# A sparse-attention mixer's relative bias added by VectorE instead of by flipping matmuls

## Chip, cores and metric

One core of a Trainium2 chip runs the whole program in one launch. The metric is the time of that launch in microseconds on the device. Three runs of the kernel before took 1752.3, 1760.15 and 1762.53 us, median 1760.15.

## What is computed

Three blocks run one after the other on 256 tokens of width 1024: an mLSTM mixer with a feed-forward part, a gated-MLP mixer with a feed-forward part, and a last block whose mixer is sparse attention beside a convolution, followed by a mixture of 16384 single-row experts. The change concerns the mixer of the last block. Cut to what matters:

```python
q = rms_norm(q.reshape(B, S, 8, 64), q_norm_g)
k = rms_norm(k.reshape(B, S, 8, 64), k_norm_g)
...
score = einsum('bqhs,bqh->bqs', relu(einsum('bqhd,bsd->bqhs', qi, ki)), wi) * idx_scale
score = where(visible, score, -inf)
_, sel = top_k(score, 64)                          # 64 keys of each query
logits = einsum('bqhd,bqkhd->bqhk', q, k[sel]) * 64 ** -0.5
logits = logits + rel_bias[t5_bucket(sel - qpos)]  # one number per head and distance
y_att = (softmax(logits) @ v[sel]) @ w_att_out
y_conv = conformer_conv(glu_in, ...) @ w_conv_out  # 31 taps per channel, layer norm, silu
g = sigmoid(gates + b_gate).reshape(B, S, 2, D)
x = x + (g[:, :, 0] * y_att + g[:, :, 1] * y_conv) @ w_out
x = x + peer(rms_norm(x, ffn_norm_g), ...)         # 128 expert rows gathered per token, twice
```

## The kernel before

The program is written per engine, with semaphores between the engines, and each engine works through its own list in order. Weights come in 1 MB slots of a ring of four (`ring`); SyncE issues all of these loads in one order written out beforehand (`ORDER`, loop from L416, the load is L427, counter h), and each load waits until its slot of four loads ago has been used. Most weight products are split in three: ScalarE makes the high part of a slot (`whi`, L539), VectorE the low part (`wlo`, L1531, which also frees the slot), and TensorE multiplies (`wide` L913, `rows` L903). Products go to two blocks of PSUM in turn (`G`), transposes to two banks (`T`), and other results to `M`. Small constants are loaded by GpSimd's queue (`load`, L444), in program order with waits between them.

Early on, TensorE makes the table of relative biases (one row per head, 384 distances) with one product; VectorE copies it to `relwork` on 8 partitions (L1727), and GpSimd writes it to DRAM as 8 rows (`rel_dram`, L473). Much later GpSimd loads it back as `relH`, 128 partitions x 8 heads x 256 (L492), where partition p starts p places further on, so that the rows stand in reversed order of queries. Between the second and third projection blocks of the first mixer (a_v, a_o and the columns of the next modulation, ada1b and ada0c) the ring load h = 14 is one of the last a_v slots.

In the last mixer, TensorE makes the indexer's queries, the convolution's input (glu), and q, k and v (blocks qkv). ScalarE copies q and k to SBUF (L752); VectorE squares them (L2027), sums per head (L2028), and multiplies by the reciprocal root (L2037) and by the gain (L2038). VectorE then finds the 64 best keys per query in 8 rounds (L2051, L2052) and turns the scores into a mask. TensorE meanwhile makes gate block 0 (`gate_product`): a product of a row of ones with the gate bias (L1247) and eight weight products for each of four quarters. It transposes q and k (VectorE copies them, L1524), makes gate block 1, and the logits: per head one product of q and k (L1268) and one product with a flipping matrix, which adds `relH` in the right order (L1271). VectorE adds the mask out of PSUM (L2079, L2087), takes the maximum (L2060), and after ScalarE's exponentials (L765) normalizes (L2067); TensorE transposes the probabilities, VectorE copies them (L2073), and TensorE multiplies by the values (L1296). Query tile 0 has 128 keys and goes through all of this first; tile 1 has 256 keys and its logits come in two halves of four heads through the same `M`. Gate blocks 2 and 3 lie between these steps; ScalarE takes each gate block through a sigmoid (L758). The convolution's taps (L1999) are VectorE's filler between all steps. Behind the mixer stand the output product, the experts' scores, and then the gathers of expert rows by GpSimd (L517).

Of the kernel before, what the change touches and what calls it, by code (L numbers as in the profile page):

```python
# [175 lines left out]
def build(nc, A, out):  # L176
    with ExitStack() as ctx:
# [92 lines left out]
        qgain, kgain = tiny(AH), tiny(AH)  # L270
# [63 lines left out]
        qsq = carve(arena, 8960, (TT, 512))  # L334
# [35 lines left out]
        rel_dram = nc.dram_tensor("rel_rows", (H, RELS), F32, kind="Internal").ap()  # L370
# [37 lines left out]
        def par(vals):  # L408

            return vals.rearrange("p (j b) n -> p b j n", b=2)  # L410


        @block.sync
        def _(sp):
            sp.dma_start(ccol, A["c"]).then_inc(sem("l_c"), 16)
            for h, (name, j) in enumerate(ORDER):  # L416
                if h - RING in PAIRED:
                    sp.wait_ge(raw_free[(h + 1) % RING], (h - 3) // RING + 1)
                    sp.sem_inc(raw_free[h % RING], 1)
                if name in COLUMNS and RAW[name, j - j % 2] % RING == RING - 1:  # L420
                    j = j + 1 - 2 * (j % 2)
                if h >= RING:
                    sp.wait_ge(raw_free[h % RING], h // RING)
                dst = ring[:, h % RING, :]
                if name in LONG or name in WIDE:
                    dst = dst.rearrange("p (h n) -> p h n", h=2)
                sp.dma_start(dst, slot_source(A["wpack"], name, j)).then_inc(raw_full[h % RING], 16)  # L427
                if h == 2:
                    sp.dma_start(xs[:, :, :], A["x"].rearrange("(t p) d -> p t d", p=P)).then_inc(sem("x_loaded"), 16)
                if h == 3:  # L430
                    for s in range(4):
                        sp.dma_start(front[:, s, :], slot_source(A["wpack"], "ada0z", s)).then_inc(sem(f"front{s // 2}"), 16)
            for t in range(TT):
                for nb in range(2):
                    n = slice(nb * 512, (nb + 1) * 512)
                    sp.wait_ge(sem("out_done"), 2 * t + nb + 1)
                    sp.dma_start(out[t * P:(t + 1) * P, n], xs[:, t, n]).then_inc(sem("stored"), 16)
            sp.wait_ge(sem("stored"), 64)
# [3 lines left out]
        def _(pool):  # L442
# [19 lines left out]
            for dst, name in ((qgain, "q_norm_g"), (kgain, "k_norm_g")):  # L462
                load(dst, A[name].partition_broadcast(P), "l_small")
# [8 lines left out]
            pool.wait_ge(m_free, SPARE0["rel"] + 1)  # L472
            pool.dma_start(rel_dram, relwork[0:H, :]).then_inc(sem("rel_out"), 16)  # L473
            pool.wait_ge(sem("rel_out"), 16)
# [17 lines left out]
            load(relH, bass.AP(rel_dram.tensor, 0, [[1, P], [RELS, H], [1, TOK]]), "l_relh")  # L492
# [3 lines left out]
            load(bgrow[0:1, :], A["b_gate"].unsqueeze(0), "l_bgate")  # L496
# [27 lines left out]
        def _(act):  # L524
# [165 lines left out]
            act.wait_ge(sem("l_small"), 80)  # L690
# [51 lines left out]
            for n, dst in enumerate((qtok, ktok, vatt)):  # L742
                if n < 2:
                    split("qkv", n + 1)
                else:
                    for a in range(2):
                        act.wait_ge(sem("qss"), a + 1)
                        nc.scalar.activation(qroot[:, a, :, :], qss[:, a, :, :], ACT.Sqrt, bias=epsc,
                                             scale=1.0 / AH).then_inc(sem("qroot"), 1)
                    act.wait_ge(sem("glu_done"), 1)  # L750
                b = block_done(act, "qkv", n)
                nc.scalar.activation(dst, G[:, b % 2, :, :], ACT.Copy).then_inc(g_free[b % 2], 1)  # L752
                if n == 0:
                    rectify(2)

            def gate_sigmoid(nb):
                b = block_done(act, "gates", nb)
                nc.scalar.activation(gates[:, :, nb * 512:(nb + 1) * 512], G[:, b % 2, :, :],  # L758
                                     ACT.Sigmoid).then_inc(g_free[b % 2], 1)
# [130 lines left out]
        def _(pe):  # L890
# [345 lines left out]
            pe.wait_ge(sem("l_bgate"), 16)  # L1236

            def gate_product(nb):

                b = BLOCK0["gates"] + nb  # L1240
                block_free(b)
                for half in range(2):
                    h, c0 = RAW["gates", 2 * nb + half], 512 * nb + 256 * half
                    w = raw(h)
                    for t in range(TT):
                        dst = G[:, b % 2, t, 256 * half:256 * (half + 1)]
                        nc.tensor.matmul(dst, ones[0:1, :], bgrow[0:1, c0:c0 + 256], start=True, stop=False)  # L1247
                        ins = product(dst, lambda k: hT[:, k, t * P:(t + 1) * P], lambda k: w[:, k, :], False)
                    ins.then_inc(raw_free[h % RING], 1)
# [9 lines left out]
            pe.wait_ge(sem("l_relh"), 16)  # L1259

            def logits(i, t, h0, nh):
                spare("logit", i)
                keys = P * (t + 1)
                for h in range(h0, h0 + nh):
# [3 lines left out]
                    nc.tensor.matmul(dst, q2T[r, h // 2, t * P:(t + 1) * P], k2T[r, h // 2, 0:keys],  # L1268
                                     start=True, stop=False)

                    ins = nc.tensor.matmul(dst, flip, relH[:, h, P - P * t:P - P * t + keys], start=False, stop=True)  # L1271
# [225 lines left out]
        def _(dve):  # L1497
# [525 lines left out]
            for a, (src, gain) in enumerate(((qtok, qgain), (ktok, kgain))):  # L2023
                read_out(dve, "qkv", a)
                if a == 1:
                    conv(0, 6, 12)
                link(V.tensor_tensor(qsq, src, src, ALU.mult))  # L2027
                V.tensor_reduce(qss[:, a, :, :], qsq.rearrange("p t (h d) -> p t h d", h=H), AX_X, ALU.add).then_inc(sem("qss"), 1)  # L2028
                dve.wait_ge(sem("qss"), a + 1)
            dve.wait_ge(sem("l_small"), 80)  # L2030
            for a, (src, gain) in enumerate(((qtok, qgain), (ktok, kgain))):
# [5 lines left out]
                link(V.tensor_tensor(v, v, bcast(qrec[:, a, :, :].rearrange("p t h -> p (t h)"), 2, AH), ALU.mult))  # L2037
                V.tensor_tensor(v, v, bcast(gain, 1, TT * H), ALU.mult).then_inc(sem("qk_normed"), 1)  # L2038
# [17 lines left out]
            copies("qT", [q2T[:, 2 * g:2 * g + 2, :].rearrange("p c n -> p (c n)") for g in range(2)])  # L2056
# [18 lines left out]

            conv(0, 12, TAPS)
            conv(2, 0, 4)
            spare_done("logit")
            spare_read(V.tensor_tensor(par(logit[:, :, 0:P]), MP, bcast(bcast(score[:, 0, 0:P], 1, 4), 1, 2), ALU.add), "logit")  # L2079
            softmax(0)  # L2080
            conv(2, 4, 9)
            normalise(0)
            conv(2, 9, 17)
            probabilities(0)
            for r in range(2):
                spare_done("logit", 1 + r)
                spare_read(V.tensor_tensor(par(logit[:, 4 * r:4 * r + 4, :]), M[:, :, :].rearrange("p b (j n) -> p b j n", n=TOK),  # L2087
                                           bcast(bcast(score[:, 1, :], 1, 2), 1, 2), ALU.add), "logit", 1 + r)
# [5 lines left out]
            conv(2, 25, TAPS)  # L2094
            probabilities(1)
# [318 lines left out]
```

## Time and profile before

| what | value |
|---|---|
| median of three runs | 1760.15 us |
| profiled execution, its time | 1761.47 us |
| profiled execution, its span | 1759.5 us |
| busy: TensorE, VectorE, ScalarE, GpSimd | 1562.8, 1063.1, 512.4, 506.0 us |
| mean granted TensorE clock | 0.974 of 2.4 GHz |
| DMA over the whole span | 486.8 MB, 277 GB/s |

Times in rows are microseconds from the span's start. A line of a timeline gives start, duration, engine, source line, operation, what it writes and reads, how many instructions are merged into it, and in brackets how long the engine had stood before it and what ended that. A line of a stretch gives its bounds, its length, the busy time and count of instructions of TensorE, its weight loads, VectorE, ScalarE and GpSimd in this order, then the granted clock of TensorE as a share of 2.4 GHz, the DMA engines' busy share and GB/s. SPq is SyncE's queue of DMA issues.

### The profile page before, as it was taken

Reading aid. Unit: us, or ns where it says so; the run is one execution under the profiler, and the core shown is the slowest. Engines: PE = TensorE matmul, PEld = TensorE weight load, DVE = VectorE, ACT = ScalarE, POOL = GpSimd, SP = SyncE. Lnnn points to the kernel's source line nnn. Section 1 sums busy time; section 2 is a strip of 40 time slices with the busy share of each in tenths; the row PEclk is TensorE's granted clock in tenths of the full one; section 3 lists DMA queues with packets and bytes.
Section 4 is the critical chain, followed back from the end, with each engine's and each line's share of the span. In section 5 each row is a group of like instructions: output and inputs, shape, how many; then the busy total and the mean of one; then the engine's idle time right before and its main releaser. Section 6 shows DMA issues by size and latency. Waiting matters only on the chain. (4 is left out here: it accounts for less than half of the span.)

```text
span 1759.5 us, 19981 instructions
## 1 busy us (share of the span) xinstructions
PE 1562.8 (89%) x7959; PEld 1101.9 (63%) x7959; DVE 1063.1 (60%) x1837; ACT 512.4 (29%) x684; POOL 506.0 (29%) x555
## 2 busy tenths in 40 slices
PE   4989999999999999989999999587777778887787
PEld 4868799888987899869876589332222223442234
DVE  3354765545368665444786649866666667675453
ACT  3340354434443355333412221212211112212111
POOL 2000000000000000000000006577777777777770
PEclk8999999999999999998998999699999999999999
DMA  9576655557567555553521348999999999999993
GB/s 362 225 267 251 266 192 173 186 191 271 203 221 261 174 187 181 187 185 136 173 96 60 120 174 342 417 418 417 418 418 418 417 418 418 418 418 418 419 419 132
DMA packets 114886, 486.80 MB, mean 277 GB/s; under 512 B 12152, under 2 KB 12320, under 8 KB 98544
## 3 DMA queue, kind: packets, MB, share of 16 engines
q0 software_dynamic: 77200, 282.18, 39.8%
q1 hardware_dynamic: 37600, 203.44, 32.3%
q8 instruction: 58, 0.95, 0.2%
q14 instruction: 28, 0.23, 0.0%
HBM read 484.51 MB, written 1.06 MB: 276 GB/s over the span
## 5 line engine op out<-in xcount | busy, mean ns | idle before, releaser
L1531 DVE TENSOR_TENSOR wlo<-ring,whi 128x2048 fp32r<-128x2048 f32 x120 | 275.1, 2292 | 287.8 <-ACT whi L539 287.4
L539 ACT ACTIVATE whi<-ring 128x2048 fp32r<-128x2048 f32 x120 | 229.4, 1912 | 362.4 <-PE G L913 177.2
L1443 PE MATMUL M<-late,cB 128*128 128x512 f32 x480 | 234.2, 614 | 53.4 <-DMA late<-in_peer_v,mod 53.4
L2254 DVE SCALAR_TENSOR_TENSOR late<-late,G 128x1024 f32<-128x1024 f32 x128 | 154.5, 1220 | 93.6 <-DMA late<-in_peer_u,mod 93.5
L1443 PEld LDWEIGHTS M<-late,cB 128*128 128x128 f32 x480 | 82.8, 189 | 203.1 <-DMA late<-in_peer_v,mod 138.1
L838 ACT ACTIVATE cB<-consts,mod 128x128 f32<-128x128 f32 x240 | 90.2, 398 | 365.3 <-PE M L1443 361.6
L1443 PE MATMUL M<-mod,cB 128*128 128x512 f32 x240 | 120.5, 628 | 28.7 <-DMA mod<-in_peer_v,mod 26.2
L517 POOL DMA_INDIRECT late<-in_peer_u,mod x128 | 121.6, 950 | 42.0 <-issue 36.0
L517 POOL DMA_INDIRECT late<-in_peer_v,mod x128 | 120.5, 942 | 39.5 <-issue 27.5
L903 PE MATMUL G<-hTl,whi 128*128 128x256 f32 x760 | 108.2, 286 | 0.0
L903 PE MATMUL G<-hTh,whi 128*128 128x256 f32 x760 | 107.8, 285 | 0.0
L1443 PEld LDWEIGHTS M<-mod,cB 128*128 128x128 f32 x240 | 42.3, 194 | 104.0 <-DMA mod<-in_peer_v,mod 68.2
L903 PE MATMUL G<-hTh,wlo 128*128 128x256 f32 x760 | 107.3, 284 | 0.0
L903 PEld LDWEIGHTS G<-hTl,whi 128*128 128x128 f32 x760 | 99.6, 195 | 0.0
L903 PEld LDWEIGHTS G<-hTh,wlo 128*128 128x128 f32 x760 | 98.9, 193 | 0.0
L903 PEld LDWEIGHTS G<-hTh,whi 128*128 128x128 f32 x760 | 98.7, 193 | 0.1
L2254 DVE SCALAR_TENSOR_TENSOR mod<-mod,G 128x1024 f32<-128x1024 f32 x64 | 76.2, 1219 | 25.6 <-DMA mod<-in_peer_u,mod 25.2
L913 PE MATMUL G<-whi,fl 128*128 128x512 f32 x320 | 87.6, 395 | 2.2 <-DVE wlo L1531 1.3
L913 PE MATMUL G<-whi,fh 128*128 128x512 f32 x320 | 87.3, 395 | 0.0
L444 POOL DMA_DIRECT2D arena<-in_norm_g x4 | 2.1, 536 | 266.0 <-DVE arena L1822 135.0
L913 PE MATMUL G<-whi,hTh 128*128 128x512 f32 x240 | 68.4, 407 | 10.9 <-DVE mod L1583 7.1
L517 POOL DMA_INDIRECT mod<-in_peer_u,mod x64 | 60.6, 947 | 49.7 <-DVE mod L2212 17.6
(392 smaller groups left out, 2502.9 us busy)
## 6 DMA issues: line engine op xcount, KB each, us to landing
ring<-in_wpack SPq DMA_DIRECT2D x188, 1024.0 KB, 5.4
late<-in_wpack SPq DMA_DIRECT2D x4, 1024.0 KB, 21.0
mod<-in_ada_b POOLq DMA_DIRECT2D x4, 512.0 KB, 9.7
arena<-in_norm_g POOLq DMA_DIRECT2D x4, 512.0 KB, 8.0
late<-in_peer_u,mod POOLq DMA_INDIRECT x128, 14.0
late<-in_peer_v,mod POOLq DMA_INDIRECT x128, 14.0
xs<-in_x SPq DMA_DIRECT2D x1, 1024.0 KB, 13.1
arena<-in_wsT POOLq DMA_DIRECT2D x1, 1024.0 KB, 8.2
```

The lines of the kernel that those rows point to most:

```text
L444: pool.dma_start(dst, src).then_inc(sem(name), 16)
L517: nc.gpsimd.indirect_dma_start(out=rowbufs[j].rearrange("p a n -> p (a n)"), out_offset=None, in_=(A["peer_u"], A["peer_v"])[kind], in_off ...
L539: nc.scalar.activation(whi[:, q % 2, :], ring[:, raw % RING, :], ACT.Copy).then_inc(hi_done, 1)
L838: nc.scalar.activation(diags[:, k % DIAGS, :], ident, ACT.Copy, scale=actv[:, t, n:n + 1]).then_inc(sem("diag_made"), 1)
L903: ins = nc.tensor.matmul(dst, lhs(k), rhs(k), start=(first and k == 0), stop=(last and k == DC - 1))
L913: ins = nc.tensor.matmul(dst, lhs(t, k0 + k), w[:, :, k, :], start=(first and n + k == 0), stop=(last and n == 2 and k == 3))
L1443: ins = nc.tensor.matmul(M[:, nb, :], diags[:, k % DIAGS, :], rowbufs[g % GBUF][:, nb, :], start=(n == 0), stop=(n == NSEL - 1))
L1531: V.tensor_tensor(wlo[:, q % 2, :], ring[:, raw % RING, :], whi[:, q % 2, :].bitcast(F32), ALU.subtract).then_inc(raw_free[raw % RING], 1)
L2254: V.scalar_tensor_tensor(out=row, in0=row, scalar=1.0, in1=G[:, t, :, :], op0=ALU.mult, op1=ALU.mult, accum_out=dots[:, t, n:n + 1]).then_ ...
```

## The change

The bias table is written to DRAM 128 times per head, by SyncE behind ring load h = 14, and is read back skewed the other way, so that each query has its row in order. VectorE adds the bias and the mask to the logits in place of the flipping products. The gate bias is loaded to all partitions, and VectorE adds it to the gate blocks in PSUM ahead of the sigmoids in place of TensorE's products. ScalarE squares q and k out of PSUM in place of VectorE. The gains of q and k are loaded as columns, multiplied into one column, and applied to q alone when its transposes are copied.

```diff
-        qsq = carve(arena, 8960, (TT, 512))
+        qsq = carve(arena, 8960, (2, TT, 512))
...
-        rel_dram = nc.dram_tensor("rel_rows", (H, RELS), F32, kind="Internal").ap()
+        rel_dram = nc.dram_tensor("rel_rows", (H, P, RELS), F32, kind="Internal").ap()
...
                 sp.dma_start(dst, slot_source(A["wpack"], name, j)).then_inc(raw_full[h % RING], 16)
+                if h == 14:
+                    sp.wait_ge(m_free, SPARE0["rel"] + 1)
+                    sp.dma_start(rel_dram, bcast(relwork[0:H, :], 1, P)).then_inc(sem("rel_out"), 16)
...
             for dst, name in ((qgain, "q_norm_g"), (kgain, "k_norm_g")):
-                load(dst, A[name].partition_broadcast(P), "l_small")
+                for r in (slice(0, AH), slice(AH, 2 * AH)):
+                    load(dst[r, :], A[name].rearrange("(d o) -> d o", o=1), "l_small")
...
-            pool.wait_ge(m_free, SPARE0["rel"] + 1)
-            pool.dma_start(rel_dram, relwork[0:H, :]).then_inc(sem("rel_out"), 16)
-            pool.wait_ge(sem("rel_out"), 16)
...
-            load(relH, bass.AP(rel_dram.tensor, 0, [[1, P], [RELS, H], [1, TOK]]), "l_relh")
+            pool.wait_ge(sem("rel_out"), 16)
+            load(relH, bass.AP(rel_dram.tensor, P - 1, [[RELS - 1, P], [P * RELS, H], [1, TOK]]), "l_relh")
...
-            load(bgrow[0:1, :], A["b_gate"].unsqueeze(0), "l_bgate")
+            load(bgrow, A["b_gate"].partition_broadcast(P), "l_bgate")
...
                 b = block_done(act, "qkv", n)
+                if n < 2:
+                    nc.scalar.activation(qsq[:, n, :, :], G[:, b % 2, :, :], ACT.Square).then_inc(sem("q_squared"), 1)
                 nc.scalar.activation(dst, G[:, b % 2, :, :], ACT.Copy).then_inc(g_free[b % 2], 1)
...
             def gate_sigmoid(nb):
-                b = block_done(act, "gates", nb)
+                b = BLOCK0["gates"] + nb
+                act.wait_ge(sem("gate_biased"), nb + 1)
...
                         dst = G[:, b % 2, t, 256 * half:256 * (half + 1)]
-                        nc.tensor.matmul(dst, ones[0:1, :], bgrow[0:1, c0:c0 + 256], start=True, stop=False)
-                        ins = product(dst, lambda k: hT[:, k, t * P:(t + 1) * P], lambda k: w[:, k, :], False)
+                        ins = product(dst, lambda k: hT[:, k, t * P:(t + 1) * P], lambda k: w[:, k, :])
...
-                    nc.tensor.matmul(dst, q2T[r, h // 2, t * P:(t + 1) * P], k2T[r, h // 2, 0:keys],
-                                     start=True, stop=False)
-
-                    ins = nc.tensor.matmul(dst, flip, relH[:, h, P - P * t:P - P * t + keys], start=False, stop=True)
+                    ins = nc.tensor.matmul(dst, q2T[r, h // 2, t * P:(t + 1) * P], k2T[r, h // 2, 0:keys],
+                                           start=True, stop=True)
...
-                link(V.tensor_tensor(qsq, src, src, ALU.mult))
-                V.tensor_reduce(qss[:, a, :, :], qsq.rearrange("p t (h d) -> p t h d", h=H), AX_X, ALU.add).then_inc(sem("qss"), 1)
+                dve.wait_ge(sem("q_squared"), a + 1)
+                V.tensor_reduce(qss[:, a, :, :], qsq[:, a, :, :].rearrange("p t (h d) -> p t h d", h=H), AX_X, ALU.add).then_inc(sem("qss"), 1)
...
-                V.tensor_tensor(v, v, bcast(gain, 1, TT * H), ALU.mult).then_inc(sem("qk_normed"), 1)
...
-            copies("qT", [q2T[:, 2 * g:2 * g + 2, :].rearrange("p c n -> p (c n)") for g in range(2)])
+            dve.wait_ge(sem("l_relh"), 16)
+            link(V.tensor_tensor(logit[:, :, 0:P], relH[:, :, P:2 * P], bcast(score[:, 0, 0:P], 1, H), ALU.add))
+            for g in range(2):
+                p = turn_done("qT", g)
+                V.tensor_scalar(q2T[:, 2 * g:2 * g + 2, :].rearrange("p c n -> p (c n)"), T[:, p, :], qkgain, None,
+                                ALU.mult).then_inc(t_free[p], 1)
...
+            def gate_bias(nb):
+                if nb == 0:
+                    dve.wait_ge(sem("l_bgate"), 16)
+                b = block_done(dve, "gates", nb)
+                V.tensor_tensor(G[:, b % 2, :, :], G[:, b % 2, :, :], bcast(bgrow[:, nb * 512:(nb + 1) * 512], 1, TT),
+                                ALU.add).then_inc(sem("gate_biased"), 1)
+
+            gate_bias(0)
             conv(0, 12, TAPS)
             conv(2, 0, 4)
             spare_done("logit")
...
             softmax(0)
+            gate_bias(1)
             conv(2, 4, 9)
             normalise(0)
             conv(2, 9, 17)
             probabilities(0)
+            gate_bias(2)
+            for n in (TURN0["probT"], TURN0["probT"] + 1):
+                dve.wait_ge(t_free[n % 2], n // 2 + 1)
+            link(V.tensor_tensor(relH, relH, bcast(score[:, 1, :], 1, H), ALU.add))
             for r in range(2):
                 spare_done("logit", 1 + r)
                 spare_read(V.tensor_tensor(par(logit[:, 4 * r:4 * r + 4, :]), M[:, :, :].rearrange("p b (j n) -> p b j n", n=TOK),
-                                           bcast(bcast(score[:, 1, :], 1, 2), 1, 2), ALU.add), "logit", 1 + r)
+                                           par(relH[:, 4 * r:4 * r + 4, :]), ALU.add), "logit", 1 + r)
...
             conv(2, 25, TAPS)
+            gate_bias(3)
             probabilities(1)
```

## Rows read from the trace of the kernel before

**Rows 1.** Page head: the span

```profile
span 1759.5 us, 19981 instructions
```

**Rows 2.** Stretches: bounds, length, busy us by engine (count), granted clock, DMA share

```profile
90.00:94.00 4.00, 4.00 (x12) 3.08 (x12) 3.93 (x3) 0.73 (x1) 0.00 (x0) 0.59 1.01 359
880.00:980.00 100.00, 96.88 (x402) 69.62 (x403) 74.54 (x182) 20.25 (x44) 0.53 (x1) 0.93 0.25 89
900.20:979.40 79.20, 76.66 (x302) 54.09 (x302) 54.82 (x118) 15.44 (x39) 0.53 (x1) 0.91 0.25 87
1060.00:1759.00 699.00, 561.42 (x1427) 244.86 (x1425) 458.81 (x1053) 130.26 (x297) 484.58 (x512) 0.98 0.98 398
```

**Rows 3.** The chain that ended last, shares by engine

```profile
DMA 17%; POOL 9%; PE 9%; DVE 5%; issue 4%; ACT 0%; POOLq 0%; DVEq 0%; ACTq 0%
```

**Rows 4.** Groups by form, 879 to 982 us: busy, mean ns | idle before

```profile
L1247 PE MATMUL G<-ybuf,ones 1*128 1x256 f32 x32 | 11.8, 450 | 0.0
L1271 PE MATMUL M<-mod,consts 128*128 128x256 f32 x16 | 7.2, 537 | 0.0
...
L1271 PE MATMUL M<-mod,consts 128*128 128x128 f32 x16 | 3.9, 326 | 0.0
```

**Rows 5.** Timeline of TensorE in the last mixer

```profile
879.77 0.69 PE L1247 MATMUL G<-ybuf,ones 1*128 1x256 f32 x2
880.39 3.72 PE L903 MATMUL G<-ring,hT 128*128 128x256 f32 x16
884.05 0.69 PE L1247 MATMUL G<-ybuf,ones 1*128 1x256 f32 x2
...
916.52 0.49 PE L1268 MATMUL M<-arena 64*128 64x128 f32 x2
...
923.18 0.88 PE L1247 MATMUL G<-ybuf,ones 1*128 1x256 f32 x2
...
979.46 2.89 PE L1296 MATMUL M<-arena 128*64 128x128 f32 x48 [0.85 <-DVE arena L2073]
```

**Rows 6.** VectorE in the last mixer, groups, then timeline

```profile
L2087 DVE TENSOR_TENSOR mod<-M,arena 128x1024 f32<-128x1024 f32 x2 | 2.5, 1225 | 8.8 <-PE M L1271 8.8
...
L2067 DVE TENSOR_TENSOR mod<-mod,small 128x2048 f32<-128x2048 f32 x1 | 2.3, 2293 | 0.0
...
897.49 1.29 DVE L1524 COPY arena<-T 128x512 f32<-128x512 f32 x2
898.99 1.29 DVE L1524 COPY arena<-T 128x512 f32<-128x512 f32 x2 [0.21 <-PE T L1028]
...
942.47 1.29 DVE L2073 COPY arena<-T 128x512 f32<-128x512 f32 x2 [4.84 <-PE T L1028]
...
964.96 0.20 DVE L2066 RECIPROCAL small<-small 128x8 f32<-128x8 f32 x1 [0.95 <-ACT mod L765]
```

**Rows 7.** A group of ScalarE, 879 to 982 us

```profile
L752 ACT ACTIVATE arena<-G 128x1024 f32<-128x1024 f32 x1 | 1.0, 1002 | 0.0
```

**Rows 8.** Timelines of SyncE's queue, ScalarE, VectorE and TensorE around h = 15

```profile
77.98 0.89 SPq L427 DMA_DIRECT2D ring<-in_wpack  x2
...
87.91 1.91 ACT L539 ACTIVATE whi<-ring 128x2048 fp32r<-128x2048 f32 x1 [0.62 <-DMA ring<-in_wpack]
...
92.11 2.29 DVE L1531 TENSOR_TENSOR wlo<-ring,whi 128x2048 fp32r<-128x2048 f32 x1
...
96.98 1.07 PE L913 MATMUL G<-whi,hTh 128*128 128x512 f32 x4
```

**Rows 9.** DMA issues (KB each, us to landing), then GpSimd's timeline

```profile
ybuf<-in_bv POOLq DMA_DIRECT2D x1, 1024.0 KB, 7.3
mod<-rel_rows POOLq DMA_DIRECT2D x1, 1024.0 KB, 7.9
...
ybuf<-in_b_gate POOLq DMA_DIRECT2D x1, 8.0 KB, 1.8
...
799.82 0.52 POOL L444 DMA_DIRECT2D ybuf<-in_b_gate  x1 [8.16 <-DVE hT L1635]
```

More of the change, by code:

```diff
@@ L269, in build @@
         qss, qroot, qrec = tiny(2, TT, H), tiny(2, TT, H), tiny(2, TT, H)
-        qgain, kgain = tiny(AH), tiny(AH)
+        qgain, kgain, qkgain = tiny(1), tiny(1), tiny(1)
         wi = tiny(TT, H)
@@ L689, in _ @@
             norm(2)
-            act.wait_ge(sem("l_small"), 80)
+            act.wait_ge(sem("l_small"), 112)
             for u in range(4):
@@ L1235, in _ @@
             simple(wide, hT, "qkv", 2, 1)
-            pe.wait_ge(sem("l_bgate"), 16)
             def gate_product(nb):
@@ L1242, in gate_product @@
                 for half in range(2):
-                    h, c0 = RAW["gates", 2 * nb + half], 512 * nb + 256 * half
+                    h = RAW["gates", 2 * nb + half]
                     w = raw(h)
@@ L1258, in _ @@
             turned("kT", 2)
-            pe.wait_ge(sem("l_relh"), 16)
             def logits(i, t, h0, nh):
@@ L2021, in _ @@
             split("qkv", 2)
-            for a, (src, gain) in enumerate(((qtok, qgain), (ktok, kgain))):
-                read_out(dve, "qkv", a)
+            for a in range(2):
                 if a == 1:
                     conv(0, 6, 12)
-                link(V.tensor_tensor(qsq, src, src, ALU.mult))
-                V.tensor_reduce(qss[:, a, :, :], qsq.rearrange("p t (h d) -> p t h d", h=H), AX_X, ALU.add).then_inc(sem("qss"), 1)
+                dve.wait_ge(sem("q_squared"), a + 1)
+                V.tensor_reduce(qss[:, a, :, :], qsq[:, a, :, :].rearrange("p t (h d) -> p t h d", h=H), AX_X, ALU.add).then_inc(sem("qss"), 1)
                 dve.wait_ge(sem("qss"), a + 1)
-            dve.wait_ge(sem("l_small"), 80)
-            for a, (src, gain) in enumerate(((qtok, qgain), (ktok, kgain))):
+            dve.wait_ge(sem("l_small"), 112)
+            link(V.tensor_tensor(qkgain, qgain, kgain, ALU.mult))
+            for a, src in enumerate((qtok, ktok)):
+                read_out(dve, "qkv", a)
                 dve.wait_ge(sem("qroot"), a + 1)
@@ L2036, in _ @@
                 v = src.rearrange("p t (h d) -> p (t h) d", h=H)
-                link(V.tensor_tensor(v, v, bcast(qrec[:, a, :, :].rearrange("p t h -> p (t h)"), 2, AH), ALU.mult))
-                V.tensor_tensor(v, v, bcast(gain, 1, TT * H), ALU.mult).then_inc(sem("qk_normed"), 1)
+                V.tensor_tensor(v, v, bcast(qrec[:, a, :, :].rearrange("p t h -> p (t h)"), 2, AH),
+                                ALU.mult).then_inc(sem("qk_normed"), 1)
             seen = [score[:, t, 0:P * (t + 1)] for t in range(TT)]
@@ L2078, in _ @@
             spare_done("logit")
-            spare_read(V.tensor_tensor(par(logit[:, :, 0:P]), MP, bcast(bcast(score[:, 0, 0:P], 1, 4), 1, 2), ALU.add), "logit")
+            spare_read(V.tensor_tensor(par(logit[:, :, 0:P]), MP, par(logit[:, :, 0:P]), ALU.add), "logit")
             softmax(0)
+            gate_bias(1)
             conv(2, 4, 9)
```

## Prediction

> **What bounds the kernel now.** I read the span first: the profiled execution has a span of 1759.5 us [rows 1] and took 1761.47 us, 1.3 us above the median of the runs shown (1760.15); the sum below is made against that execution. The stretches come next [rows 2]: from 1060 us on, while expert rows are gathered, the DMA engines are busy 0.98 of the time at 398 GB/s. Nothing in the change touches that part, so it only starts earlier or later. The stretch that the change edits, 880 to 980 us, is another matter: TensorE is busy 96.9 of 100 us there and VectorE 74.5, with the DMA at a quarter. The chain [rows 3] is followed back from the end through DMA, GpSimd and TensorE for 44% of the span, so it shows only what lies behind 985 us; ahead of that I go by which engine waits. In 880 to 980 us VectorE stands before TensorE's results, 4.8 us in one such wait [rows 6], and TensorE hardly waits. So the last mixer is bound by TensorE, and what leaves TensorE there is gained until VectorE becomes late. The change also puts a transfer into the front of the kernel, on SyncE's queue between two weight loads; there the reader is to look at the wait of ScalarE and VectorE for weights that have just landed [rows 8].
>
> **What leaves TensorE.** Sixteen products of a row of ones with the gate bias go: each takes from 879.77 to 880.39 us, 0.62 us [rows 5], 9.9 us in all. Sixteen flipping products go: eight of 128 columns and eight of 256 [rows 4]. Between 916.52 and 923.18 us [rows 5] eight pairs of a query-key product and a flip took 6.66 us, so the flips are half, 3.3 us; the eight of 256 columns cost as much as a gate bias pair each, 0.62 us, 5.0 us together. That is 18.2 us at full clock. The groups' busy time is 22.9 us [rows 4], more because matmuls overlap and part of them ran at half clock.
>
> **What VectorE gets.** Four additions of the gate bias in PSUM (128x1024, priced as the nearest add out of PSUM, 1.23 us [rows 6]), one 128x2048 add of bias and mask (2.29 us, as the nearest of that size) and one of 128x1024 (1.23 us) ahead of the first logits. It loses two squares and two multiplications by a gain, all of that size; the small product of the gains costs 0.2 us, by its neighbours among the tiny operations. ScalarE gets two squares of 1.0 us as the copy out of the same block [rows 7]. The query copy scaled by a column is priced as the copy it replaces. The extra small loads of gains on GpSimd's queue cost issue time of 0.52 us each [rows 9] long before anybody needs them, and the gate bias for all partitions is 1 MB as the b_v row is, 7.3 us [rows 9], issued at 799.82 us and wanted at 895: hidden by 95 us, unless it came 90 us later.
>
> **The last mixer, step by step.** The square of q sits ahead of the copy and of the rectification that VectorE waits for; VectorE's next weight split comes after that, and TensorE, which waits for it, begins the third q/k/v block 0.6 us later. Squares and gains being off VectorE (4 x 1.23 us), top-k ends at 892.6 instead of 897.5 [rows 6], the new addition at 893.8. TensorE, with products of 3.66 us (884.05 less 880.39 [rows 5]) and no bias, ends the first gate block at 895.0, so now VectorE waits for it, and the copies of kT end at 898.3 where they ended at 900.3 [rows 6]. From there VectorE is what counts. Between 900.2 and 979.4 us it worked 54.8 of 79.2 us [rows 2]. It now has four bias additions and the 2.29 us addition more, 62.0 us. What waits stay: 1 us for the second half of the logits, whose product can start only when VectorE has read the first half; 1 us for the exponentials, as before [rows 6]; 1.2 us for the last transposes. Attention times values thus starts at 898.3 + 62.0 + 3.2 = 963.5 where it started at 979.46 [rows 5]: 16.0 us earlier, of 18.2 that TensorE was freed from. Queued behind the new waits: the gate sigmoids on ScalarE wait for the bias additions, and the bank of the third block for the first sigmoid, some 14 us before TensorE asks; the fourth addition stands ahead of the last probability copies and TensorE's transposes wait for it, 1.2 us, contained in the sum. TensorE stands for 4 us before the second half of the logits, so its clock can fall to half; after the stop that ended at 90 us the granted clock was 0.59 over 4 us [rows 2], which is 1.2 GHz for 3.3 of them, and 1.7 us lost. Bounds of this part: 17.5 us with no wait at all beyond 1.7, and 13 if the half clock lasts as long as it did ahead of 957 us.
>
> **The write of the bias table.** It moves from GpSimd's queue, 12 KB, to SyncE's, where it becomes 8 heads x 128 copies x 1536 bytes, 1.57 MB, all of it read from 8 partitions, and stands between the loads h = 14 and h = 15, issued together at 77.98 us [rows 8]. The load behind it is the second half of the last a_v weights. Before, that half was split by ScalarE from 87.91 us (it waited for nothing but the landing), VectorE's part ran from 92.11 to 94.40, and TensorE took it up at 96.98 [rows 8]. A landing later by W costs W + 1.91 + 2.29 of split from 87.91 on, less 96.98: W - 4.9 us, and nothing below 4.9. Nothing behind gives it back, since four ring slots let no load be issued before earlier ones are used up.
>
> No row shows so large a write from so few partitions. From below: at 398 GB/s [rows 2] it takes 4.0 us. From above: the row with the fewest partitions is the gate bias, 8 KB into one partition in 1.8 us [rows 9], 4.6 GB/s, so 36 GB/s for eight, and 43 us. Taking off the 0.52 us of issue [rows 9], 8 KB went in 1.28 us: 6.4 GB/s a partition, 51 GB/s for eight, 30.7 us. The ends are far apart; the write resembles the gate bias (few partitions) and not the ring loads (8 KB through each of 128), so I take 30.7 us: a stop of 25.8 us, and 1.7 us more for the half clock behind it.
>
> The Trainium skill speaks against the write too: its page "SBUF — State Buffer", section "Door 1: The DMA port swizzle", says that a transfer's rate depends on how many of SBUF's sixteen ports its partitions reach, and its table gives 27.6 GB/s for four partitions behind one port. Partitions 0 to 7 reach two, by which I estimate 54 GB/s, 29 us, and a sum of 1771 us; no row of this trace shows that rate.
>
> **Sum.** 1761.5 - 16.0 + 25.8 + 1.7 = 1773.0 us, against the median of the runs 1772. The first mixer loses more than the last one wins.
>
> **Rivals.** First, the write is quick. If each source partition keeps one of the 16 DMA engines busy at its share of 398 GB/s, 24.9 GB/s, eight give 199 GB/s and 7.9 us: TensorE stops 3.0 us, and the sum is 1748.5; at 4.0 us it does not stop, and it is 1745.5. For it speaks that the load of the table back into SBUF, 1024 pieces of 1 KB, lands in 7.9 us [rows 9]; against it, that this one uses 128 partitions. The sign turns at a write of 19.2 us (19.2 - 4.9 + 1.7 = 16.0).
>
> The Trainium skill's page "DMA: Bandwidth & Descriptors", section "Rules for kernel authors", says that an outermost dimension below 16 confines a transfer to so many engines; here that would be eight engines, the 1748.5 us again; no row of this trace shows the number of engines of a transfer.
>
> Second, the write lies between, 10 to 25 us: 1750 to 1766, no change that can be told. Third, the write is as slow as I say and the last mixer gives only 8 us, because VectorE, now without idle time, holds up TensorE at both logits and the half clock stays until the fourth gate block: 1781 us. Against it: VectorE's 62 us are summed from rows, and it begins them 2 us earlier.
>
> **Numbers.** Write of 25 to 43 us with the last mixer as worked out: 0.50, 1765 to 1787, likeliest 1772. Quick write: 0.27, 1744 to 1750. Between: 0.13. Slow write and small gain: 0.10, 1779 to 1790. About 0.5%, 9 us, is what a measurement of this kernel can tell from no change. Faster by more: the quick write and a few of the second, 0.29. Within: the rest of the second and the lower third of the forecast, 0.29. Slower: 0.42. The range 1746 to 1785 leaves out the far ends of the first rival and of the slow cases.
>
> **What would show it.** Right: the load behind the table's write lands tens of us later than 87.9 us; ScalarE's wait for it, and TensorE's stop in the second a_v block, about 26 us; the DMA moves near 50 GB/s meanwhile; in the last mixer no bias and flip groups on TensorE, VectorE without idle time, attention times values 16 us sooner counted from the start of the gates. Wrong: a landing of that load before 100 us; VectorE waiting again for TensorE's logits; or a later start of the gathers than the two parts make together.

## The result and the profile after

The changed kernel took 1768.56 us (median of 12 runs, 1764.39 to 1774.65), the kernel before beside it 1756.05 us (12 runs, 1747.07 to 1762.53). The ratio is 1.0085, interval 1.0064 to 1.0106: slower by 12.5 us. The profiled execution has a span of 1772.1 us against 1759.5 [rows 1], 12.6 us more.

The front comes first. This is ScalarE of the changed kernel splitting loads h = 14 and h = 15, then the other engines around it (timelines; the answer to [rows 8]):

```profile
78.92 0.84 SPq L430 DMA_DIRECT2D rel_rows<-arena  x1
...
85.87 1.91 ACT L541 ACTIVATE whi<-ring 128x2048 fp32r<-128x2048 f32 x1 [12.90 <-DMA ring<-in_wpack]
119.11 1.91 ACT L541 ACTIVATE whi<-ring 128x2048 fp32r<-128x2048 f32 x1 [31.33 <-DMA ring<-in_wpack]
...
94.98 1.07 PE L918 MATMUL G<-wlo,hTh 128*128 128x512 f32 x4
123.47 2.07 PE L918 MATMUL G<-whi,hTh 128*128 128x512 f32 x4 [27.42 <-DVE wlo L1531]
```

Load h = 14, ahead of the write, comes when it did; h = 15, behind it, comes 33.24 us later. In the kernel before the two splits start 2.53 us apart (85.38 and 87.91), so the write delays what stands behind it by 30.7 us. TensorE stands 27.42 us, and its next matmuls take 2.07 us instead of 1.07, the half clock. Two stretches of the changed kernel show the transfer (columns as in [rows 2]):

```profile
88.00:92.00 4.00, 1.68 (x7) 1.42 (x8) 3.97 (x3) 0.00 (x0) 0.00 (x0) 1.00 0.46 48
...
104.00:112.00 8.00, 0.00 (x0) 0.00 (x0) 0.00 (x0) 0.00 (x0) 0.00 (x0) 0.50 0.75 154
```

In the first stretch the write runs alone: the DMA moves 48 GB/s with 0.46 of its engines' time, while VectorE and TensorE still work on what came before. In the second, where other loads run beside it, no engine has anything left to do.

The last mixer, TensorE's timeline in the changed kernel (the answer to [rows 5]):

```profile
911.54 13.98 PE L908 MATMUL G<-ring,hT 128*128 128x256 f32 x64
925.36 1.04 PE L1033 MATMUL T<-consts,arena 128*128 128x128 f32 x8
...
941.93 1.16 PE L1270 MATMUL M<-arena 64*128 64x128 f32 x16
943.02 14.08 PE L908 MATMUL G<-ring,hT 128*128 128x256 f32 x64
957.22 1.09 PE L1033 MATMUL T<-consts,mod 128*128 128x128 f32 x8
958.24 1.13 PE L1270 MATMUL M<-arena 64*128 64x256 f32 x8
969.34 2.08 PE L1270 MATMUL M<-arena 64*128 64x256 f32 x8 [9.96 <-DVE mod L2106]
971.35 14.73 PE L908 MATMUL G<-ring,hT 128*128 128x256 f32 x64
985.92 1.04 PE L1033 MATMUL T<-consts,mod 128*128 128x128 f32 x8
989.50 1.70 PE L1033 MATMUL T<-consts,mod 128*128 128x128 f32 x8 [2.55 <-DVE arena L2079]
991.99 5.09 PE L1296 MATMUL M<-arena 128*64 128x128 f32 x48 [0.79 <-DVE arena L2079]
...
998.41 1.98 PE L1313 MATMUL G<-ring,arena 128*128 128x512 f32 x4 [0.30 <-DVE arena L2117]
```

A gate block takes 13.8 us (911.54 to 925.36) and the eight logits of tile 0 take 1.1 us. But TensorE now waits 9.96 and 2.55 us for VectorE, and attention times values takes 5.09 us where it took 2.89 [rows 5], at the half clock behind the second of these waits. VectorE, a stretch and then two groups from 900 to 992 us (the answers to [rows 2, 6]):

```profile
928.90:992.00 63.10, 49.69 (x246) 41.77 (x245) 61.21 (x123) 17.74 (x41) 0.53 (x1) 0.90 0.33 114
```

```profile
L1999 DVE SCALAR_TENSOR_TENSOR mod<-arena,small,mod 128x256 f32<-128x256 f32 x110 | 44.2, 476 | 0.1
L2086 DVE TENSOR_TENSOR G<-G,ybuf 128x1024 f32<-128x1024 f32 x4 | 4.9, 1223 | 0.0
```

It works 61.2 of 63.1 us there, where it worked 54.8 of 79.2 [rows 2]: the bound has gone over to it. 39 us of its work there are convolution taps that were filler before; the group's other 12 taps lie ahead of 928.9 us.

The accounts below use one length, that of the last mixer: from the first product of the third q/k/v block to the first product of the attention branch (L1313). Before it is 868.72 to 983.67 us, 114.95; after it is 900.55 to 998.41, 97.86: 17.1 us gained. The first gather starts 14.8 us later than before (1074.79 against 1060.01).

### The profile page after: what moved, and what is told of

The parts are those of the page before. It is cut to its first block, busy times and chain, and to the rows that moved or that the text cites. A ratio compares the mean times of both kernels' runs of the same rounds, so it can differ in the third digit from the quotient of the medians.

```text
span 1772.1 us, 19864 instructions
## 1 busy us (share of the span) xinstructions
PE 1535.4 (87%) x7895; PEld 1092.0 (62%) x7895; DVE 1065.8 (60%) x1840; ACT 514.2 (29%) x686; POOL 506.2 (29%) x556
## 4 chain that ended last, share of the span: by engine, by line
PE 46%; DMA 22%; DVE 16%; POOL 10%; issue 4%; ACT 1%; SPq 0%; POOLq 0%; DVEq 0%; ACTq 0%
PE G L908 19%; PE G L918 18%; DMA ybuf<-in_peer_u,mod 8%; POOL late L519 5%; DMA ring<-in_wpack 4%; DMA late<-in_peer_v,mod 2%; POOL mod L519 2%; DVE mod L1999 2%; DVE wlo L1531 2%; PE M L1443 2%; DMA mod<-in_peer_v,mod 2%; POOL arena L519 2%; DMA late<-in_peer_u,mod 2%; DMA mod<-in_peer_u,mod 1%; PE T L908 1%
## 5 line engine op out<-in xcount | busy, mean ns | idle before, releaser
L519 POOL DMA_INDIRECT late<-in_peer_u,mod x128 | 121.1, 946 | 42.0 <-issue 30.2
L918 PEld LDWEIGHTS G<-whi,hTh 128*128 128x128 f32 x240 | 46.2, 198 | 52.6 <-DVE wlo L1531 27.8
```

Of the source, the lines that this page charges most:

```text
L519: nc.gpsimd.indirect_dma_start(out=rowbufs[j].rearrange("p a n -> p (a n)"), out_offset=None, in_=(A["peer_u"], A["peer_v"])[kind], in_off ...
L918: ins = nc.tensor.matmul(dst, lhs(t, k0 + k), w[:, :, k, :], start=(first and n + k == 0), stop=(last and n == 2 and k == 3))
```

## Experiments

"Delay" is the distance of the splits of h = 14 and h = 15 on ScalarE, less the 2.53 us of before; "mixer" is the length just named. Both come from the one profiled execution of each kernel. Times are medians, each beside its own runs of the kernel before.

| kernel | us | before beside it | ratio, 95% interval | delay | mixer |
|---|---|---|---|---|---|
| changed kernel | 1768.6 | 1756.1 | 1.0085, 1.0064 to 1.0106 | 30.7 | 97.9 |
| own queue | 1751.7 | 1757.9 | 0.9977, 0.9959 to 0.9994 | 0 | 95.2 |
| 64 copies | 1752.2 | 1757.9 | 0.9977, 0.9959 to 0.9994 | 13.7 | 96.8 |
| 16 copies | 1740.9 | 1757.9 | 0.9920, 0.9892 to 0.9947 | 1.3 | 96.8 |
| write alone | 1782.3 | 1757.9 | 1.0146, 1.0102 to 1.0190 | 30.2 | 115.0 |
| from 128 partitions | 1760.0 | 1755.9 | 1.0020, 0.9999 to 1.0040 | 4.0 | 115.0 |
| long pieces | 1775.5 | 1755.9 | 1.0132, 1.0082 to 1.0181 | 27.6 | 108.6 |
| every fourth partition | 1764.2 | 1754.2 | 1.0044, 1.0021 to 1.0067 | 7.9 | 115.0 |
| from 16 partitions | 1766.0 | 1754.2 | 1.0082, 1.0053 to 1.0112 | 13.1 | 113.4 |
| gate bias on TensorE | 1746.2 | 1755.9 | 0.9955, 0.9936 to 0.9974 | 1.0 | 102.0 |
| flips on TensorE | 1744.6 | 1755.9 | 0.9947, 0.9929 to 0.9964 | 0 | 101.1 |
| additions on GpSimd | 1743.0 | 1754.2 | 0.9934, 0.9909 to 0.9958 | 0 | 98.3 |
| gate block 2 on TensorE | 1740.4 | 1756.1 | 0.9910, 0.9889 to 0.9930 | 0 | 94.3 |

**Is it the write, and does it go by bytes?** The write alone, put into the kernel before:

```diff
+                if h == 14:
+                    sp.wait_ge(m_free, SPARE0["rel"] + 1)
+                    sp.dma_start(rel_dram, bcast(relwork[0:H, :], 1, P)).then_inc(sem("rel_out"), 16)
```

> The kernel before with only the write of 128 copies behind h = 14 on SyncE's queue (the table is read back from the first copy of each row, as before); gate bias and flips stay on TensorE. Theory: load h = 15 lands at about 119 us instead of 88, TensorE stands 27 us, and nothing gives it back: 1756 plus 29, 1785 us. Rival (later stages have slack that takes the stop up, and the two parts of the change do not add): 1757 to 1770 us.

Then the changed kernel with fewer copies, read back in loads of as many partitions (64 shown; 16 alike):

```diff
-                    sp.dma_start(rel_dram, bcast(relwork[0:H, :], 1, P)).then_inc(sem("rel_out"), 16)
+                    sp.dma_start(rel_dram, bcast(relwork[0:H, :], 1, 64)).then_inc(sem("rel_out"), 16)
...
+            for i in range(P // 64):
+                load(relH[64 * i:64 * (i + 1)], bass.AP(rel_dram.tensor, P - 1 - 64 * i, [[RELS - 1, 64], [64 * RELS, H], [1, TOK]]), "l_relh")
```

> The changed kernel with 64 copies of each row in place of 128 (the table is then read back in two loads of 64 partitions, which start at different places of the rows), in the same place. Theory (the time of the write goes by its bytes out of 8 partitions): 15.4 us instead of 31, the stop shrinks by 15.4, 1753 us. Rival (the place in the queue, the wait for the table, or a fixed cost of such a write counts, not the bytes): 1766 to 1769 us.

> The changed kernel with 16 copies of each row and eight loads of 16 partitions that read the table back. Theory: the write takes 4 us, below the 4.9 us that TensorE has in hand, the stop is gone and only the last mixer's gain is left: 1756 less 17, 1739 us. Rival (the last mixer's gain is lost somewhere behind it, and the changed kernel is slower for that): 1750 to 1757 us.

All three came out near the theory: 1752.2 us for 1753, 1740.9 for 1739, and the write alone 3 us below it. That one's four runs scatter widely, though: 1776.4 and 1776.6 us at a mean granted clock of 0.976, 1788.0 and 1792.5 at 0.967 and 0.966, and the profiled one is the slowest of them. The lines that decide are ScalarE's splits of h = 14 and h = 15, with 64 copies and then with 16:

```profile
85.83 1.91 ACT L542 ACTIVATE whi<-ring 128x2048 fp32r<-128x2048 f32 x1 [13.04 <-DMA ring<-in_wpack]
102.09 1.91 ACT L542 ACTIVATE whi<-ring 128x2048 fp32r<-128x2048 f32 x1 [14.35 <-DMA ring<-in_wpack]
```

```profile
85.32 1.91 ACT L542 ACTIVATE whi<-ring 128x2048 fp32r<-128x2048 f32 x1 [12.76 <-DMA ring<-in_wpack]
89.18 1.92 ACT L542 ACTIVATE whi<-ring 128x2048 fp32r<-128x2048 f32 x1 [1.95 <-DMA ring<-in_wpack]
```

From 16 to 64 to 128 copies the delay goes 1.3, 13.7, 30.7 us: 0.26 us for each copy of 12 KB, 47 GB/s. With the stop gone, the mixer's gain stands at the end, 17 us. Within the noise the two parts of the change add up: 1782.3 less 1757.9 is +24.4 (interval 17.9 to 33.4), 1740.9 less 1757.9 is -17.0 (-19.0 to -9.3), together +7.4 where the whole change cost 12.5; the traces give +31.2 (the third q/k/v block of the write alone starts at 899.89, against 868.72) and -17.1 (the changed kernel's mixer), together +14.1, where the first gather of the changed kernel comes 14.8 later.

**Is it the queue?** The write as it is, on GpSimd's queue where the small one was:

```diff
+            pool.wait_ge(m_free, SPARE0["rel"] + 1)
+            pool.dma_start(rel_dram, bcast(relwork[0:H, :], 1, P)).then_inc(sem("rel_out"), 16)
             pool.wait_ge(m_free, SPARE0["pv1"] + 1)
```

> The changed kernel, with the same write of 128 copies issued by GpSimd's queue, where the kernel before had its 12 KB write, in place of SyncE's queue behind h = 14. Theory (the write is slow because its 1.57 MB leave 8 partitions, and it costs what it does because load h = 15 stands behind it): the write takes as long as ever, some 31 us from about 40 us on, but no weight load stands behind it; the stop of 27 us goes and the last mixer's gain is left, 1739 to 1745 us. Rival (the write holds half of the 16 DMA engines, whatever its queue, and all loads beside it lose that half): weight loads between 40 and 71 us land some 5 us later each, TensorE's stops move there, 1750 to 1760 us. Rival (the loss does not come from the write): 1768 us.

The time lies in the range of the first rival, and TensorE's stop moved, as that rival said. The write's issue on GpSimd, with KB and us to landing, and TensorE's timeline in this kernel:

```profile
rel_rows<-arena POOLq DMA_DIRECT2D x1, 1536.0 KB, 42.4
```

```profile
66.93 1.12 PE L907 MATMUL G<-hTh,wlo 128*128 128x256 f32 x8
75.75 3.49 PE L952 MATMUL G<-ring,cB 128*32 128x128 f32 x64 [7.70 <-DMA ring<-in_wpack]
```

Nothing stands behind the write any more, but it lasts longer, 42.4 us, and a weight load beside it comes so late that TensorE stands 7.70 us where it stood for nothing before, with a half clock behind it (3.49 us for what took 1.95). That the write holds half of the DMA engines, the reason which the rival gave, was not varied here. So another queue saves most of the stop, and fewer bytes save all of it.

**What makes the write slow?** Four additional writes of the same 1.57 MB that nobody reads, each in the same place of the kernel before, whose own small write stays. The source changes:

```diff
+                    sp.dma_start(extra, bcast(xs[:, 0, 0:RELS], 1, 8)).then_inc(sem("extra"), 16)
...
+                    sp.dma_start(extra, bcast(xs[0:H, :, :].rearrange("p t d -> p (t d)"), 1, 24)).then_inc(sem("extra"), 16)
...
+                    sp.dma_start(extra, bcast(xs[0:32:4, 0, 0:RELS], 1, P)).then_inc(sem("extra"), 16)
...
+                    sp.dma_start(extra, bcast(xs[0:16, 0, 0:RELS], 1, 64)).then_inc(sem("extra"), 16)
```

> The kernel before, and behind h = 14 an additional write of 1.57 MB that nobody reads, in pieces of 1536 bytes as the table's, but out of 128 partitions (8 copies of 384 numbers of each partition of xs) in place of 8. Theory (8 source partitions, or the 8 DMA engines that serve them, set the rate): the write takes 4 to 8 us, load h = 15 lands by 96 us where it landed at 118.7 with the write alone, the stop is at most 3 us, 1757 to 1761 us. Rival (each piece of 1536 bytes costs one DMA engine 0.26 us wherever it comes from; 16 engines in place of 8 then only halve the time): 16 us, landing at about 101 to 104 us, 1767 us. Rival (it is the size and the place alone): 31 us, 1783 us.

> The kernel before, and behind h = 14 an additional write of 1.57 MB that nobody reads, out of 8 partitions as the table's, but in pieces of 8 KB (24 copies of the 2048 numbers of each of 8 partitions of xs) in place of 1536 bytes. Theory (8 source partitions bound the rate): 27 to 31 us as before, landing at 115 to 119 us, 1779 to 1785 us. Rival (short pieces bound it, and 8 engines move long ones at their share of 398 GB/s): 8 us, landing by 97 us, 1757 to 1762 us.

> The kernel before, and behind h = 14 an additional write of 1.57 MB that nobody reads, out of 8 partitions, 128 copies of 384 numbers each, as the table's, but the partitions are 0, 4, 8, ... 28 in place of 0 to 7. Theory (8 rows keep 8 DMA engines busy, each at the 6.4 GB/s that one partition gave): 31 us as with neighbours, landing of h = 15 at 115 to 119 us, 1778 to 1785 us. Rival (neighbouring partitions share a way out of SBUF; the Trainium skill's page on SBUF, section on the DMA port swizzle, has partitions 0 to 31 behind eight ports and 0 to 7 behind two): 8 us, landing by 96 us, 1757 to 1762 us.

> The kernel before, and behind h = 14 an additional write of 1.57 MB that nobody reads, out of 16 neighbouring partitions, 64 copies of 384 numbers each. Theory (6.4 GB/s for each source partition): 102 GB/s, 15.4 us, landing of h = 15 at about 102 us, DMA share near 0.95 while the write runs alone, 1765 to 1769 us. Rival (the rate of neighbouring partitions together is bounded at about 50 GB/s): 31 us, 1779 to 1785 us. Rival (it is the count of copies from one partition): as from 128 partitions, 1757 to 1762 us.

ScalarE's splits of h = 14 and h = 15 with the source on every fourth partition, a stretch of the same kernel while its write runs almost alone, and a stretch of the kernel with 16 neighbouring partitions:

```profile
84.81 1.91 ACT L543 ACTIVATE whi<-ring 128x2048 fp32r<-128x2048 f32 x1 [13.68 <-DMA ring<-in_wpack]
95.21 1.91 ACT L543 ACTIVATE whi<-ring 128x2048 fp32r<-128x2048 f32 x1 [8.49 <-DMA ring<-in_wpack]
```

```profile
84.00:86.00 2.00, 1.90 (x4) 0.59 (x4) 0.58 (x2) 1.19 (x1) 0.00 (x0) 1.00 0.52 198
```

```profile
88.00:92.00 4.00, 1.60 (x7) 1.31 (x8) 3.97 (x3) 0.00 (x0) 0.00 (x0) 0.97 0.90 102
```

Out of 128 partitions the delay is 4.0 us and the time 1760.0, as its theory said, and longer pieces change little (27.6 us). Eight partitions that stand four apart delay the next load by 7.9 us instead of 30.7, with as many rows, pieces and bytes. That refutes the theory as the expectation had it, that each of eight rows or engines has 6.4 GB/s: with 10.4 us between the two splits, one partition gave at least 1.57 MB / 8 / 10.4 us = 19 GB/s, and in the stretch shown eight move 198 GB/s, 25 each. So the rival's 8 us came true; its time missed, 1764.2 us against at most 1762. Neighbours share: eight give 48 GB/s, sixteen 102. The sixteen alone would not have told this, since 6.4 GB/s for each partition gives 102 too, as their expectation had it. Whether four neighbours share one way out or eight, these runs do not tell apart. The Trainium skill says in "SBUF — State Buffer", section "Door 1: The DMA port swizzle", that four neighbouring partitions lie behind one port and partitions 0 to 15 behind four, at 104 GB/s; the 102 GB/s of the row agree. The Trainium skill's page "DMA: Bandwidth & Descriptors", section "Rules for kernel authors", confines a transfer with an outermost dimension of 8 to eight engines; the DMA share of 0.46 in the changed kernel agrees with that. It is not what costs 31 us, as the spaced source has eight rows too and moves 198 GB/s with 0.52. "Long pieces" ended below its 1779 us; its profiled execution has a mixer 6.4 us shorter than before, which is told at the end.

**Which part of the late gain is whose?** From the version with 16 copies, the gate bias back on TensorE; and from the changed kernel, flips, small table and VectorE's addition of the mask alone put back as they were before:

```diff
-                act.wait_ge(sem("gate_biased"), nb + 1)
+                b = block_done(act, "gates", nb)
...
+                        nc.tensor.matmul(dst, ones[0:1, :], bgrow[0:1, c0:c0 + 256], start=True, stop=False)
...
-            gate_bias(0)
```

> The version with 16 copies, with the gate bias back on TensorE (sixteen products of a row of ones) and the four bias additions off VectorE. Theory (in the changed last mixer VectorE is the bound, and TensorE stands idle some 12.5 us between its logits and its transposes): TensorE gets 9.9 us back that fit into its idle time, VectorE loses 4.9, and the time is 1738 to 1743 us, as the version with 16 copies (1741). Rival (TensorE still bounds the mixer, each us taken from it counts): 1750 us.

```diff
+                    ins = nc.tensor.matmul(dst, flip, relH[:, h, P - P * t:P - P * t + keys], start=False, stop=True)
...
-            link(V.tensor_tensor(relH, relH, bcast(score[:, 1, :], 1, H), ALU.add))
```

> The changed kernel with only the gate bias, squares and gains moved: the flipping products are back on TensorE, the table is written once (12 KB on GpSimd's queue) and loaded as before, VectorE adds the mask to the logits as before and not the bias. Theory (the flips are the larger part: the eight logits of query tile 0 took 6.7 us with them and 1.1 without, and the two halves of tile 1 must lie in VectorE's way again): half of the gain is left, 1746 to 1750 us. Rival (both parts of TensorE's relief give the same end since VectorE bounds the mixer either way): 1739 to 1742 us. Rival (the flips were hidden, and the gate bias, squares and gains give it all; then it is below the version with 16 copies): under 1739 us.

The first missed its range by 3.2 us; the second ended 1.4 us below its own, which is within the noise. With the gate bias back the mixer takes 102.0 us, with the flips back 101.1, with neither 96.8: against 115.0 these are 13.0 and 13.9 us of gain, and both moves together make 18.2, not 26.9. Squares and gains have moved in all three versions, so their share is counted in both gains, and no run measured it alone. With the bias on TensorE, VectorE waits again; three of its lines:

```profile
897.89 1.41 DVE L2063 TENSOR_SCALAR arena<-T,small 128x512 f32<-128x512 f32 x2 [4.18 <-PE T L1033]
...
935.78 1.29 DVE L2081 COPY arena<-T 128x512 f32<-128x512 f32 x2 [2.71 <-PE T L1033]
...
964.01 1.29 DVE L2081 COPY arena<-T 128x512 f32<-128x512 f32 x2 [4.93 <-PE T L1033]
```

These are its waits for the transposes of q, of the first and of the last probabilities. So "VectorE sets the end" is too simple: with four biases more, TensorE comes last at these three places, and the 9.9 us that the expectation put back on it come out as 5.2 (102.0 less 96.8).

**Can VectorE be relieved?** Both additions of bias and mask moved to GpSimd, with 16 copies and the write on GpSimd's queue:

```diff
+            nc.gpsimd.tensor_tensor(logit[:, :, 0:P], relH[:, :, P:2 * P], bcast(score[:, 0, 0:P], 1, H),
+                                    ALU.add).then_inc(sem("masked"), 1)
+            pool.wait_ge(sem("masked"), 1)
+            nc.gpsimd.tensor_tensor(relH, relH, bcast(score[:, 1, :], 1, H), ALU.add).then_inc(sem("masked"), 1)
```

> The version with 16 copies, the write on GpSimd's queue at the place that the kernel before had, and the two additions of bias and mask (128x1024 and 128x2048, both out of SBUF) made by GpSimd in place of VectorE. Theory (VectorE's summed work sets the end of the changed last mixer): 3.5 us less on VectorE and 1.3 us less stop at the front, attention times values 3 to 5 us earlier counted from the first gate block, 1736 to 1738 us against 1741. Rival (GpSimd's additions last beyond 938 us of that run, where the second half of the logits needs them, or slow VectorE down beside them): 1741 us or more.

The rival came true, by its second condition: GpSimd's additions slow VectorE down. GpSimd's two lines, and VectorE's stretch beside the second one (bounds, length, VectorE's busy time and instructions, clock, DMA share, GB/s):

```profile
895.51 2.36 POOL L503 TENSOR_TENSOR mod<-mod,arena 128x1024 f32<-128x1024 f32 x1 [32.60 <-DVE arena L2065]
897.95 4.52 POOL L506 TENSOR_TENSOR mod<-mod,arena 128x2048 f32<-128x2048 f32 x1
```

```profile
898.00:902.50 4.50, 4.50 (x2) 1.00 0.04 18
902.50:907.00 4.50, 4.50 (x12) 1.00 0.49 160
```

While GpSimd adds, VectorE gets through 2 instructions, afterwards through 12 in the same time: one convolution tap, 0.4 us otherwise (15.1 us for 38 of them in the version with 16 copies), lasts until GpSimd has finished. The 38 taps of that group took 18.9 us here, and the 3.5 us taken from VectorE are lost again. The Trainium skill's page "SBUF — State Buffer", section "SBUF: two separate sides", has GpSimd and a VectorE instruction with two inputs in SBUF lock a shared port pair for a whole instruction; the tap, which has two, agrees.

The bias of gate block 2 alone back on TensorE, where it stands idle, with the write on GpSimd's queue:

```diff
+                        if nb == 2:
+                            nc.tensor.matmul(dst, ones[0:1, :], bgrow[0:1, c0:c0 + 256], start=True, stop=False)
...
-            gate_bias(2)
```

> The version with 16 copies, the write on GpSimd's queue at the place that the kernel before had, and the bias of gate block 2 alone back on TensorE, which stands idle 10 us behind that block; VectorE keeps the biases of blocks 0, 1 and 3. Theory (VectorE's summed work sets the end of the changed last mixer, TensorE has room only between the logits of query tile 1): 1.2 us less on VectorE, 2.5 us more on TensorE inside its idle time, 1.3 us less delay at the front: 1738 to 1740 us, TensorE's stop before the second half of the logits 6 to 7 us instead of 10. Rival (as with all four biases on TensorE, each us on TensorE comes out at the end): 1741 to 1744 us.

```profile
935.45 2.08 PE L1276 MATMUL M<-arena 64*128 64x256 f32 x8 [6.27 <-DVE mod L2111]
...
957.63 2.89 PE L1302 MATMUL M<-arena 128*64 128x128 f32 x48 [0.85 <-DVE arena L2085]
```

TensorE's stop is 6.27 us as expected, attention times values runs at full clock again, and the mixer takes 94.3 us, the shortest of all. The time, 1740.4 us, lies between the ranges of theory and rival and does not tell it from the version with 16 copies (intervals 0.9889 to 0.9930 and 0.9892 to 0.9947). Both beat the kernel before by 16 to 17 us and the changed kernel by 28.

## The prediction, step by step

- **The write, 30.7 us: the number held, its reason did not.** The delay is 30.7 us. But it was priced at 6.4 GB/s for each partition, from 8 KB in 1.28 us [rows 9]. With partitions four apart the first rival's price, 7.9 us, is what is measured, 25 GB/s a partition. The 8 KB row is no rate of a partition; that eight times it came near the rate of eight neighbours was chance. The step that failed is "the write resembles the gate bias (few partitions)": what counts is which partitions.
- **The stop, W less 4.9 us = 25.8.** It is 27.4 by the wait alone. TensorE came to it 0.9 us early, since its clock was full from 90 us on where the kernel before had half [rows 2], and the front of this execution ran 0.5 us later; less these it is 26.0.
- **Half clock behind the stop, 1.7 us.** The modulation block behind the second a_v block starts at 136.74 us instead of 107.28. Less the 0.5 us of the front and the 26.0, 3.0 us are left: 1.3 us short.
- **TensorE freed of 18.2 us: too little.** A gate block fell from 17.0 us (879.77 to 896.78) to 13.8, four times 3.2 in place of 2.5; eight logits fell from 6.66 us to 1.1 and not to 3.3. It did not matter, because VectorE had become the bound, as the step said.
- **Attention times values 16.0 us earlier.** Counted from the third q/k/v block it is 19.3 us (110.74 to 91.44), 2.2 of which its own half clock takes back, so the branch behind it gains 17.1. VectorE's 62.0 us of work and 3.2 of waits, 65.2, are 63.1 in the trace.
- **TensorE stands 4 us before the second half of the logits: 9.96.** The rest of a group of taps, the copies of the first probabilities, the third gate bias, the addition of bias and mask and the addition for the first half stand ahead on VectorE. It costs little, as the step had it: the version that cuts it to 6.27 us gains 2.5 us in the mixer, the clock included.
- **Third rival, a gain of only 8 us because VectorE holds up TensorE.** It does hold it up, twice, with the half clock behind each; the gain is 17 all the same.
- **The sum.** 1773.0 for the profiled execution, 1773.93 measured; against the median of the runs shown, 1760.15, the loss was put at 11.9 us and is 12.5 beside the runs of the same chip. That it came so near is in part luck. By the third q/k/v block the changed kernel is 31.8 us late (900.55 against 868.72), where the prediction's terms make 28.1 (25.8, 1.7 and the 0.6 that it put ahead of this block); 2.4 us of it came behind the modulation block, 0.5 of them as a longer wait for this block's weights, and the rest stays open. From this block on the gain is 17.1 us where 16.6 were forecast. From the first gather to the end the changed kernel takes 697.3 us and not 699.5 (1772.1 less 1074.79, 1759.5 less 1060.01), 2.2 us less, which no run explains and which makes up for most of the difference. The 44% of [rows 3] also hold VectorE's 5 and 4 of issue; nothing in the sum hangs on that.

## What to carry to other kernels

Before a transfer is put into a queue of weight loads, look at which partitions it leaves from: the same bytes delayed the next load by 31 us from eight neighbours and by 8 from eight that stand four apart, and everything behind waits for it. A delay costs only what goes beyond the slack behind it: with a write eight times smaller 1.3 us of delay are left, and the whole late gain stayed. When work moves from one engine to another, count what the receiving engine shares a port with, and leave on the first engine what fits into the idle time that the move makes there.

## What the runs showed of the hardware

Eight query-key products of 64 rows took 1.1 us when they stood alone (941.93 to 943.02); with a flip of 128 rows behind each, the sixteen products took 6.66 us [rows 5], both at a granted clock of 1.00.

The last mixer of the kernel before does not always take the same time. In the kernel with long pieces its code is unchanged, yet it took 108.6 us and not 115.0. Stretches around the logits, in the kernel before and then in the one with long pieces:

```profile
924.00:942.00 18.00, 18.00 (x73) 14.08 (x73) 13.53 (x31) 5.50 (x18) 0.00 (x0) 0.92 0.17 58
942.00:958.00 16.00, 14.68 (x42) 6.88 (x40) 6.67 (x12) 2.31 (x2) 0.00 (x0) 0.78 0.20 67
```

```profile
948.70:966.70 18.00, 18.00 (x81) 13.96 (x82) 14.71 (x33) 7.05 (x20) 0.00 (x0) 1.00 0.19 65
966.70:982.70 16.00, 14.68 (x52) 8.25 (x53) 9.84 (x18) 2.24 (x7) 0.54 (x1) 1.00 0.23 92
```

The granted clock stays at 1.00 in one and falls to 0.92 and 0.78 in the other; TensorE is as busy in both. Why it fell in one only stays open, as no run varied that alone. Against this full-clock mixer the shortest changed one gains 14.3 us, not 20.7, so part of the late gain in the traces is the clock. The kernel with 16 neighbouring partitions lies between, at 113.4 us; the other three whose mixer is unchanged took 115.0.
